# Gathering the paged values in plain step order in a two-layer decoder kernel

**Profiler page.** The page is one execution under the profiler, slowest core; times in us unless marked ns, Lnnn a source line. Parts: engine busy times, 40 slices in busy tenths (PEclk is TensorE's granted clock), DMA queues, the critical chain, the costliest instruction groups (busy, mean ns, idle before and its releaser), DMA issues.

```text
span 1591.9 us, 18747 instructions
## 1 busy us (share of the span) xinstructions
PE 1508.4 (95%) x7096; PEld 1205.8 (76%) x7096; DVE 1006.2 (63%) x2034; ACT 254.1 (16%) x527; POOL 62.7 (4%) x72
## 2 busy tenths in 40 slices
PE   8999988889999999999999799799999999999995
PEld 6887644467888888888888677687888888888883
DVE  2362454568776676766754776777776766767635
ACT  3000123412100101001212221021101001011222
POOL 0012124100000000000000000000000000000000
PEclk9999998799999999999999999899999999999997
DMA  8215768312222222222212121122222222222201
GB/s 324 106 33 162 198 193 245 118 69 80 79 80 80 79 80 80 85 93 93 88 65 98 53 80 53 56 80 71 88 80 79 80 80 79 80 80 100 76 24 56
DMA packets 39323, 152.35 MB, mean 96 GB/s; under 512 B 6657, under 2 KB 19362, under 8 KB 26434
## 3 DMA queue, kind: packets, MB, share of 16 engines
q1 hardware_dynamic: 34114, 134.37, 24.5%
q0 software_dynamic: 5120, 16.78, 3.6%
HBM read 148.11 MB, written 3.02 MB: 95 GB/s over the span
## 4 chain that ended last, share of the span: by engine, by line
PE 91%; DVE 4%; issue 1%; another core or an unknown queue 1%; DMA 1%; ACT 1%; SPq 0%; DVEq 0%; ACTq 0%
PE psum L477 64%; PE psum L451 19%; PE psum L580 1%; PE psum L685 1%; PE psum L436 1%; PE psum L615 1%; DMA arena<-in_keys 1%; PE psum L706 1%; PE psum L694 1%; PE psum L643 1%; PE psum L651 0%; PE psum L565 0%; SPq L358 0%; DMA ring<-in_weights 0%
## 5 line engine op out<-in xcount | busy, mean ns | idle before, releaser
L477 PE MATMUL psum<-arena 128*128 128x272 f32 x1920 | 457.6, 395 | 0.0
L477 PEld LDWEIGHTS psum<-arena 128*128 128x128 f32 x1920 | 366.2, 191 | 75.7
L1005 DVE TENSOR_TENSOR arena<-psum,arena 128x272 f32<-128x272 f32 x544 | 240.2, 442 | 261.2 <-PE psum L477 239.8
L451 PE MATMUL psum<-A,ring 128*128 128x272 f32 x832 | 197.8, 400 | 7.6 <-DMA ring<-in_weights 7.6
L477 PE MATMUL psum<-B,ring 128*128 128x272 f32 x704 | 179.2, 397 | 15.7 <-ACT B L784 7.6
L451 PEld LDWEIGHTS psum<-A,ring 128*128 128x128 f32 x832 | 160.5, 194 | 43.6 <-DMA ring<-in_weights 7.6
L477 PEld LDWEIGHTS psum<-B,ring 128*128 128x128 f32 x704 | 134.2, 192 | 44.7 <-ACT B L784 8.4
L477 PE MATMUL psum<-arena,ring 128*128 128x272 f32 x640 | 159.7, 392 | 0.0
L477 PE MATMUL psum<-A,ring 128*128 128x272 f32 x576 | 145.1, 394 | 11.3 <-DVE A L1376 9.3
L477 PEld LDWEIGHTS psum<-arena,ring 128*128 128x128 f32 x640 | 121.3, 190 | 24.8
L477 PEld LDWEIGHTS psum<-A,ring 128*128 128x128 f32 x576 | 109.8, 191 | 34.8 <-DVE A L1376 9.8
(11 more groups left out here) (193 smaller groups left out, 1269.0 us busy)
## 6 DMA issues: line engine op xcount, KB each, us to landing
ring<-in_weights SPq DMA_DIRECT2D x99, 1024.0 KB, 4.8
arena<-in_keys SPq DMA_DIRECT2D x128, 144.0 KB
arena<-in_attw SPq DMA_DIRECT2D x1, 3072.0 KB, 21.0
h<-in_xT SPq DMA_DIRECT2D x4, 544.0 KB, 7.2
out_yT<-A SPq DMA_DIRECT2D x8, 272.0 KB, 2.3
arena<-in_pemb SPq DMA_DIRECT2D x2, 544.0 KB, 6.2
arena<-in_bias SPq DMA_DIRECT2D x1, 640.0 KB, 6.5
B<-in_rope SPq DMA_DIRECT2D x1, 544.0 KB, 12.5
```

Of the source, the lines that this page charges most:

```text
L451: last = pe.matmul(slot(t)[0:w.shape[-1], i, 0:TH], w, x[:, k, TH * i:TH * i + TH], start=k == 0, stop=k == ks - 1)
L477: end = pe.matmul(bank(g, n), lhs[:, c, :], x(c), start=c == 0, stop=c == 3)
L1005: ins = dve.tensor_tensor(out, bank(g, n), more, ALU.add)
```

**Starting point.**

- median of 3 executions: 1594.2 us (1591.0 to 1595.83)
- profiled execution: 1593.7 us, span 1591.9 us
- TensorE busy in the span: 1508.4 us (95%), mean granted clock 0.968
- GpSimd busy in the span: 62.7 us (4%)
- values, by the software queue: 16.78 MB in 5120 packets
- keys, weights and the rest, by the hardware queue: 134.37 MB in 34114 packets

**Reference program.**

```python
def _mla_attend_paged(q_lat, q_pe, ckv, kpe, pool_ckv, pool_kpe, page_table):
    past_c = pool_ckv[page_table]          # (8, 16, 128, 256)
    past_p = pool_kpe[page_table]          # (8, 16, 128, 32)
    s_past = (einsum('bthr,bnsr->bhtns', q_lat, past_c)
              + einsum('bthp,bnsp->bhtns', q_pe, past_p)).reshape(b, h, t, n_past)
...
    pr = softmax(concatenate([s_past * ATTN_SCALE, s_new], -1))
    return (einsum('bhtns,bnsr->bthr', pr_past, past_c)
            + einsum('bhtk,bkr->bthr', pr[..., n_past:], ckv))
```

**Patch.** The list of the order in which GpSimd gathers the steps is dropped; it walks the steps 0 to 15 in their order. The counts of `v_used` that each gather waits for are the same for each step as before, written out by step: 1 and 2 for steps 6 and 7, 3 to 6 for steps 10 to 13, 7 and 8 for steps 8 and 9, 9 and 10 for steps 14 and 15. Buffers and consumers stay.

```diff
-V_ORDER = [0, 1, 2, 3, 4, 5, 6, 7, 10, 11, 12, 13, 8, 9, 14, 15]
...
-            for n, s in enumerate(V_ORDER):
+            for s in range(16):

                 if 2 <= s < 6:
                     pool.wait_ge(psum_full, T_COL[2 * (s + 3) + 1] + 1)
                 elif s >= 6:
-                    pool.wait_ge(v_used, n - 5)
+                    pool.wait_ge(v_used, {6: 1, 7: 2, 8: 7, 9: 8, 14: 9, 15: 10}.get(s, s - 7))
                 for bb in range(4):
                     pool.indirect_dma_start(
                         v_buf(v_slot(s))[:, bb, :], None, rows,
```

**Estimate beforehand.** DMA engines were taken to bound the stretch, with TensorE waiting for keys. About 3 and 1.5 us of stalls plus 2 us of clock gave 6 to 7 us, all on the path: 1588 us, range 1581 to 1597 us.

**Outcome.** Run time went up by 0.51%.

| | before | after |
|---|---|---|
| median of 9 executions each | 1594.46 us | 1602.95 us |
| lowest to highest | 1591.0 to 1598.61 us | 1600.85 to 1605.54 us |
| profiled span | 1591.9 us | 1602.0 us |

The ratio after to before is 1.0051, 95% interval 1.0038 to 1.0063: the change made the kernel about 8.5 us slower. The forecast was 1588 us.

A forecast was written before the change was run, and what follows sets the result against it.

The forecast's parts named there:

- The key stretch: 216 to 297 us, first half of paged values consumed while second-half keys stream in; removing 4 MB of gathers saves 6 to 7 us.
- The larger stall: Key transfer of 5.96 us from 254.4 us in the chain of waits; about 3 us of it was to go.
- The stall of 1.75 us: At 245.2 us, a stall in the same busy stretch; about 1.5 us of it was to go.
- The granted clock: 0.52 in the 8 us after the last stall though TensorE is busy; its return was to give 2 us more.
- their landing should be off the path, in the idle gap: Moved gathers issue from about 267 to 287 us; step 10 is consumed only after 299 us, so they cost nothing.
- the moved groups: Gathers of steps 10 to 13, each about 5 us issue time, queued behind steps 8 and 9; nothing added.
- The other side: Moved groups disturb TensorE, 2 us each, and second-half values are held up: 1600 us; chance of slower by over 0.3%: 0.09.
- a late step 12 or 13: Part of the case for 1600 us: a late gather holds up the second half of the values.

**Why the prediction was wrong.**

**The key stretch gained, but not by the mechanism that the prediction gave.** The prediction said that TensorE waits for keys there, and that taking 4 MB of gathers away from the key transfers would save 6 to 7 us. The last key scores start at 261.8 us instead of 272.8 us, 11.1 us earlier (8.6 us with the four groups left out, 9.6 us with SyncE loading them, each against the same 272.8 us), so the sign was right and the term too small. Its source was misread. The larger stall, put down to 5.96 us of key transfer, ended for TensorE at 262.32 us, 2.0 us after the keys had landed at 260.35 us. TensorE waited 3.0 us there for the prompt's softmax chain. That chain had been stopped by ScalarE, which could not take over finished scores: their last matmul ended at 256.04 us and the update came at 259.36 us, 3.3 us late, beside the gathers of step 13 (253.69 to 258.4 us). The stall of 1.75 us has the same form: scores done at 241.16 us, their update at 244.07 us, beside the gathers of step 11 (238.42 to 243.1 us). In the kernel before:

```profile
244.09 0.60 ACT L868 ACTIVATE arena<-psum 128x512 f32<-128x512 f32 x1 [2.86 <-remote]
...
259.38 0.60 ACT L868 ACTIVATE arena<-psum 128x512 f32<-128x512 f32 x1 [3.78 <-remote]
...
262.32 0.69 PE L694 MATMUL psum<-ident,rbuf 128*128 128x128 f32 x2 [3.00 <-issue]
```

After, with no gather near, ScalarE takes over the same scores as at 244.09 us at once:

```profile
241.13 0.59 ACT L865 ACTIVATE arena<-psum 128x512 f32<-128x512 f32 x1
```

So moving the gathers removed late updates here and made later ones behind. Whether the key transfers add to such delays no run here separates. The granted clock did return: it was 1.00 instead of 0.84 from 256 to 264 us.

**The step that failed: "their landing should be off the path, in the idle gap".** The sum put the moved groups at nothing in their new place, and they cost 19.7 us. The landing was indeed in time. The last packet of the moved gathers ended at 287.2 us, and the first of these steps was consumed at 311.0 us. What cost the time was the gathers while they ran, not a late landing. Between 264 and 288 us the semaphore updates of TensorE came up to 22 us late, VectorE and ScalarE waited for them (12.7 and 12.8 us in their longest waits), and so did TensorE, which idled 6.4 and 11.9 us for their answers. The stretch from the last key scores to the first values of the second half grew from 24.9 to 44.6 us. The gap was idle for the DMA engines only; for the softmax chain of the prompt's attention, in which TensorE, VectorE and ScalarE hand each other small pieces, it was the critical path.

**The main cause.** The kernel became slower because the plain step order lets GpSimd issue steps 9 to 13 in one run of 20 indirect gathers from 259.95 to 284.7 us, and TensorE's semaphore updates are held back while it lasts. Four measurements show it. With the four moved groups left out the kernel took 1582.6 us. With the same bytes loaded by SyncE in the same place it took 1584.1 us. With half the bytes but the same gathers it took 1604.2 us, like the changed kernel's 1602.95 us. With all the work done, but with pauses put in front of three of the four moved groups, it took 1590.0 us, 13 us less than back to back. The account of the profiled executions closes: 11.1 us gained among the keys, 19.7 us lost behind them and 0.7 us more among the last values are 9.3 us of the 10.1 us between the two spans.

**What had held it in check.** Before, GpSimd waited before each of steps 10 to 13 until TensorE had consumed the step that had the buffer, which TensorE tells by an update of `v_used`. A late TensorE also held up the next group, so a long run could not form. The change kept each step's condition, but put steps 10 to 13 behind step 9, when their conditions had long been met.

**The other side, as the prediction put it.** It named disturbance by the moved groups "in their new place as they did in the old one", 2 us each, and a late step 12 or 13, for 1600 us in all. The disturbance was what happened; the size was 4.9 us a group (19.7 us for four), and no step came late. Its own terms do not reach 1600 us: four times 2 us against 6.5 us of gain is 1595.7 us, inside the range. A better price was to be had from the trace of before: where steps 14 and 15 go out back to back, from 299.1 to 308.8 us, the chain of waits has two pieces of 4.09 and 4.27 us with an unknown releaser, with no key traffic near them:

```profile
300.63 4.09 another core or an unknown queue
...
306.33 4.27 another core or an unknown queue
```

Those two pieces had no cause in the profile, and the prediction passed over them. Four groups at 4.2 us are 16.7 us against 6 to 7 us of gain: 1594.2 + 16.7 - 6.5 = 1604.4 us. This estimate, made afterwards, lands close to what was measured partly by luck: the loss is 3.0 us and the gain 4.6 us too low in it. Nor is it a price for any group: with pauses put between them the same stretch grew by 7.0 us (24.9 to 31.9 us) instead of 19.7 us.

**What stays open.** What holds the updates back is not shown: the runs separate the gathers of GpSimd from the bytes and from loads by SyncE, but not the writing of descriptors from the lookup or another part of that path. Nor is it shown how long a run may be, or when a single group costs: beside a single group updates came 2.9 and 3.3 us late in the kernel before, while in the kernel with pauses a group of four alone behind the keys left no wait of unknown releaser in the chain. Separating the last two groups in the order of before brought nothing that the timing could confirm (1594.8 against 1592.2 us); the second then arrived late. The delays are read from modelled matmul ends; the waits of VectorE and ScalarE do not depend on that model.

**What to carry to other kernels.**

A wait in front of an indirect gather may do a second job as a brake: before moving gathers to where their conditions are already met, count how many will go out without a pause and what small-step work runs beside them. An idle DMA queue is not an idle path; price what gathers hold up while they run as well as their landing, and take the price from a place in the trace where they already run back to back. A stall that the chain names after a DMA is not always one: see whether the engine starts again when the DMA lands, and what the instruction that it waited for had waited for. A piece of the chain with an unknown releaser is a cost with a cause: look at what runs beside it before moving more of that there.

**What the runs showed of the hardware.**

Beside gathers that GpSimd issues, semaphore updates of TensorE came late, and single groups of four were enough: 2.9 and 3.3 us in the kernel before, with the update about 1 us after the group's last issue had ended (244.07 against 243.1 us, 259.36 against 258.4 us). Beside the 20 gathers of steps 9 to 13 some came about 20 us late, the last of them at 288.2 to 288.4 us. It happens outside the prompt's softmax chain as well: beside one group from 188.64 to 193.4 us of the kernel before, the update of finished scores came at 194.40 us, 3.3 us late, and TensorE idled 4.0 us behind it:

```profile
195.07 1.28 PE L589 MATMUL psum<-arena 96*128 96x32 f32 x5 [3.98 <-ACT arena L868]
```

It does not always happen. In the kernel with pauses, three updates beside step 11 (275.67 to 280.4 us) came within 0.02 us of the modelled end of their matmul. Eight gathers back to back from 111.3 to 121.6 us, beside 41 large matmuls, cost TensorE no time, but it made only one semaphore update meanwhile, at 119.94 us, and this one was on time. The window of the kernel before (stretch; busy PE, PEld, DVE, ACT, POOL; granted clock, DMA share, GB/s):

```profile
111.00:122.00 11.00, 11.00 (x41) 8.77 (x40) 9.37 (x27) 0.00 (x0) 8.15 (x8) 0.83 0.57 154
```

What makes the difference was not tried. A gather's slice on GpSimd is not its transfer: in the changed kernel the last issue ends at 284.7 us and the last packet at 287.2 us. The Trainium skill, "Perfetto Trace Analysis", section "DMA Instruction — SWDGE (GPSIMD)", says the same, that this slice ends with the generation of descriptors and not with the data; by that rule, the trace agrees.
